# Reordered sums and entries, and output-projection weights loaded as pieces over 128 partitions, in a hybrid attention decoder step

## The chip, the cores and the metric

The kernel runs on one core of a Trainium2 chip. The metric is device time in microseconds (us) for one execution of the whole program, the median of three runs. The engines are TensorE (PE, with its weight loads shown as PEld), VectorE (DVE), ScalarE (ACT), GpSimd (POOL) and SyncE (SP); each takes its instructions strictly in the order in which the program lists them and waits on semaphores. SP issues most transfers; the core has 16 DMA engines.

## The reference

One step of a two-layer decoder for 512 prompt tokens and 32 sample tokens, all float32. Layer 0 mixes tokens by sparse attention with three branches, layer 1 by a matrix LSTM; each is followed by a gated feed-forward network with a causal convolution. What the change touches is the output projection of layer 0 and the two matrix products of both feed-forward networks:

```python
    return o @ w_out, kv[:, :, :4], win[:, T - w_keep:]        # attention: (T, 1024) @ (1024, 1024)

def conv_ffn(h, buf, w_up, conv_w, conv_b, w_down):
    T = h.shape[1]
    u = h @ w_up                                               # (T, 1024) @ (1024, 8192)
    full = jnp.concatenate([buf.astype(u.dtype), u], axis=1)
    c = conv_b + sum(conv_w[j] * full[:, j:j + T] for j in range(CONV_W))
    y = jax.nn.gelu(c[..., :D_FF], approximate=True) * c[..., D_FF:]
    return y @ w_down, full[:, T:]                             # (T, 4096) @ (4096, 1024)
```

Around each stand RMS norms and a residual add: `xp = xp + rmsnorm(yp, g1)`, then `conv_ffn(rmsnorm(xp, g2), ...)`, then the next norm and add.

## The kernel before

All 544 tokens are worked on together, features on the partitions. A tile such as HT (the normed input) or OT (the attention's output, in the same memory as HT) is 128 partitions by 8 feature blocks by 544 tokens; a half h of the tokens is 272 columns. Weights stream through a ring of four slots (`R`, in the tile `ring`); a slot holds 1024 rows by 256 columns of a weight matrix as 128 partitions by 8 blocks by 256.

Most large products are done by a seven-product scheme for 2 by 2 blocks (Strassen's, in Winograd's form). With weight blocks a11, a12, a21, a22 and token blocks b11, b12, b21, b22, DVE forms four weight sums s1 to s4 and four token sums t1 to t4, PE multiplies seven pairs (number 1: a11 with b11, 2: a12 with b21, 3: s4 with b22, 4: a22 with t4, 5: s1 with t1, 6: s2 with t2, 7: s3 with t3; the up stage numbers them otherwise), and ACT and DVE copy and add the results out of PSUM. So PE waits for a slot's load, then for its sums, then for a free bank.

The order on every engine is written by hand, and no scheduler changes it. Counts of semaphores are taken from tables such as `A_SUMS`, the order in which the projection's weight sums are made; a table and the code that issues the work must agree.

The output projection: four column quarters p of 256 columns, each in one ring slot (`W_AO + p`). SP loads a slot by four transfers, one for each of four head groups of 256 weight rows: 64 partitions (the 64 features of a head) by 4 heads by 256 columns. The loads of quarters 0 and 1 are issued when earlier attention work has left their slots, quarters 2 and 3 when PE has finished the attention's values (the wait on `s_spv`, PE's line 1020). Quarter 0 is used first, by plain products (`out_part`, line 3169) that fill gaps between the last pieces of attention work; then six groups of seven products follow (`out_group`, line 3199): half 0 of quarters 1, 2, 3 and half 1 of quarters 0, 1, 2; the rest is plain again (line 3226). DVE makes the sums of a quarter in `out_sums` (line 4044) and the adds of a group in `out_adds` (line 4063), between them the gathers of squares for the norm (`gather`, line 3962).

The feed-forward network: the up product's first column group is entered by `first_sums` on PE (line 3260), whose five products need the second half's normed tokens. DVE makes these in `token_sums`: `scaled` (line 4022) writes one block of 272 columns to HT, line 4384 turns the first four blocks into t1 in place, two at a time, line 4388 makes t2 and line 4391 t3 and t4. PE's waits follow the five steps of `steps`. In the down product, DVE makes weight sums (`weight_sums`, lines 4369 to 4375) and sums of hidden tokens (`hidden_sums`, lines 4400, 4401, 4404) by turns; PE starts on hidden block 2 (`kg` 2) after blocks 0 and 1.

Of the kernel before, what the change touches and what calls it, by code (L numbers as in the profile page):

```python
# [33 lines left out]
HEADS, GROUPS, HPG, HD = 16, 4, 4, 64  # L34
# [7 lines left out]
RING = 4  # L42
# [109 lines left out]
A_PRODUCTS = (1, 2, 5, 6, 7, 3, 4)  # L152
A_ADDS = ("c11", "u2", "u4", "u3", "c22", "c12", "c21")
A_READER = {2: "c11", 3: "c12", 4: "c21", 6: "u2", 7: "u3"}
A_SUMS = [(1, x) for x in ("s3", "s1", "s2", "s4")] + [(0, "s3"), (0, "s1")]
A_SUMS += [(p, x) for p in (2, 3) for x in ("s3", "s1", "s2", "s4")] + [(0, "s2"), (0, "s4")]
A_TOKENS = ("t1", "t2", "t3", "t4")
APR, AEV, AAC, ASU, AXS = 7 * Q_GROUPS + 14, 7 * Q_GROUPS, 2 * Q_GROUPS + 2, 4 * Q_GROUPS + 8, 4
PR0, EV0, AC0, SU0, XB0 = ([n + a, 2 * n + a + w] for n, a, w in ((APR, 36, 0), (AEV, 42, 28), (AAC, 12, 0),
# [7 lines left out]
def normed(idx, h):  # L167

    return 8 * NRM_ORDER.index((idx, h))
# [75 lines left out]
QUAD_BANKS = ((0, 1, 7, 2), (3, 4, 5, 6))  # L245
QUAD_PARTS = (1, 2, 6, 7, 5, 3, 4)

Q_LOADS, AO_LOADS = 4, 4


def freed(k):
# [14 lines left out]
def trunk(nc, A, O, at, n_const):  # L266
    ctx = ExitStack()
    with ctx:
# [16 lines left out]
        R = ring[:, :].rearrange("p (s k c) -> p s k c", s=RING, k=KT)  # L285
# [112 lines left out]
        P1T = [RT[:, 0:HALF], RT[:, HALF:T]]  # L398
# [2350 lines left out]
        def _(sp):  # L2749
# [38 lines left out]
            for k in range(4):  # L2788
                kk = W_AO + k
                sp.wait_ge(s_mm, freed(kk - RING))  # L2790
                if k < 2:
                    sp.wait_ge(s_jp, TURN["k", NP2 - 1, 1, 3] + 1)
                else:
                    sp.wait_ge(s_spv, NB)
                for gp in range(2):
                    for g2 in range(2):
                        sp.dma_start(R[64 * g2:64 * g2 + 64, kk % RING, 4 * gp:4 * gp + 4, :],
                                     w_out_rows[2 * gp + g2, :, :, k * 256:(k + 1) * 256].rearrange("h d c -> d h c"))\
                            .then_inc(s_w[kk % RING], 16)

            for c in range(2):
# [76 lines left out]
        def _(pe):  # L2878
# [363 lines left out]
            def ffn(l):  # L3242
# [24 lines left out]
                t1 = lambda k: HT[:, k, HALF:T]  # L3267
                t2, t3, t4 = (lambda k: XS[:, 0, k, :]), (lambda k: XS[:, 1, k, :]), (lambda k: XS[:, 2, k, :])

                def first_sums(l, blocks, su, bank):  # L3270

                    a21, s4, s2, s3, a22 = blocks
                    steps = ((2, a21, t1, su + 2, s_xs, XB0[l] + 5 * l + 1), (6, s4, b22, su + 4, s_nrm, normed(2 + 4 * l, 1) + 8),
                             (4, s2, t2, su + 3, s_xs, XB0[l] + 5 * l + 3), (1, s3, t3, su + 1, s_xs, XB0[l] + 5 * l + 4),
                             (5, a22, t4, su + 4, s_xs, XB0[l] + 5 * l + 5))
                    for n, (j, lhs, rhs, sums, tokens, count) in enumerate(steps):
                        pe.wait_ge(s_su, sums)
                        pe.wait_ge(tokens, count)
                        if l:
                            pe.wait_ge(s_soe, 9 + n)  # L3280
                        later = (lambda k: pe.wait_ge(s_xs, XB0[l] + 5 * l + 2) if k == 2 else None) if j == 2 else None
                        product(bank(j), lhs, rhs, True, True, later).then_inc(s_pr, 1)

                def deep_products(s, n):

# [283 lines left out]
        def _(act):  # L3569
# [201 lines left out]
            def ffn(l):  # L3771
# [56 lines left out]
                for g in range(FU):  # L3828
                    if g // 2 in DEEP:
                        if g % 2 == 0:  # L3830
                            deep(g // 2)
                        continue
                    u = FU * l + g
                    if g:
                        newest(g - 1)
                    order = ((0, 1, P1T), (1, 2, Q7T), (2, 3, Q5T)) if g else ((0, 1, P1T), (2, 4, Q5T), (1, 7, Q7T))
                    for j, done, dst in order:
                        act.wait_ge(s_pr, PR0[l] + 7 * u + done)
                        copy(dst[g % 2], PS[:, (7 * g + j) % 8, 0:HALF]).then_inc(s_ac, 1)
                    if g:  # L3840
                        gelu(g - 1)
# [70 lines left out]
        def _(dve):  # L3912
# [156 lines left out]
            def before_first_ffn():  # L4069
# [3 lines left out]
                out_tokens(1)  # L4073
                out_adds(0, A_ADDS)
                gather(1, 0, range(1, 2))
                out_sums(0, ("s3", "s1"))
                out_sums(2, ("s3", "s1", "s2", "s4"))
                out_adds(1, A_ADDS)
                gather(1, 0, range(2, 4))
                out_sums(3, ("s3", "s1", "s2", "s4"))  # L4080
                out_sums(0, ("s2", "s4"))
                out_adds(2, A_ADDS[0:6])
                gather(1, 0, range(4, 6))
                out_adds(2, A_ADDS[6:7])
# [292 lines left out]
            def token_sums(l):  # L4377

                b11, b12, b21, b22 = HT[:, 0:4, 0:HALF], HT[:, 0:4, HALF:T], HT[:, 4:8, 0:HALF], HT[:, 4:8, HALF:T]
                x = 2 + 4 * l  # L4380
                for k in (0, 2):
                    scaled(x, 1, range(k, k + 2))
                    dve.wait_ge(s_nrm, normed(x, 1) + k + 2)
                    tt(b12[:, k:k + 2], b12[:, k:k + 2], b11[:, k:k + 2], sub).then_inc(s_xs, 1)
                scaled(x, 1, range(4, 8))
                dve.wait_ge(s_nrm, normed(x, 1) + 8)
                dve.wait_ge(s_xs, XB0[l] + 5 * l + 2)
                tt(XS[:, 0], b12, b22, sub).then_inc(s_xs, 1)
# [23 lines left out]
            def ffn(l):  # L4412
# [293 lines left out]
                dve.wait_ge(s_ul, 2 * FU * (l + 1))  # L4706
                hidden_sums(l, 0, ("second",))
                hidden_sums(l, 1, ("second",))
                for part in range(2):
                    weight_sums(l, FU + 2, part)  # L4710
                hidden_sums(l, 2, ("first", "second"))
                for part in range(2):
                    weight_sums(l, FU + 3, part)
                hidden_sums(l, 3, ("first", "second"))
# [340 lines left out]
```

## Time and profile before

| | us |
|---|---|
| median of the runs (lowest to highest) | 2047.05 (2045.99 to 2047.7) |
| the profiled execution's own time | 2045.94 |
| its span, first to last instruction | 2044.2 |
| PE busy | 2002.7 |
| PEld busy | 1680.5 |
| DVE busy | 1621.0 |
| ACT busy | 628.1 |
| POOL busy | 294.3 |

The page says how long each engine was busy in the span. The list of waits says who waited for whom and how long; a wait for several things is put down to the last of them. Engines in order of time show where an instruction starts and, in square brackets, how long its engine had been idle and what ended that. A float32 matmul stands there as two instructions. The durations of matmuls overlap: the next starts before the last has drained.

### The profile page before, as it was taken

What the parts mean: (1) busy time and instruction counts of PE and PEld (TensorE: products, weight loads), DVE (VectorE), ACT (ScalarE), POOL (GpSimd) and SP (SyncE); (2) the same over time, 40 slices, a digit from 0 to 9 for tenths busy, and PEclk for the clock granted to TensorE, in tenths of its full rate; (3) what the DMA queues carried; (4) which work ended last, traced back from release to release, by engine and by line L of the source; (5) the groups of instructions that cost most, each with busy time, mean ns of one, the idle gap of its engine ahead of it and who ended that gap; (6) DMA issues with size and microseconds to landing.
All of it is one profiled execution on the core that took longest, in us unless ns stands there. A gap on an engine that the chain in (4) does not pass through costs nothing.

```text
span 2044.2 us, 36503 instructions
## 1 busy us (share of the span) xinstructions
PE 2002.7 (98%) x13158; PEld 1680.5 (82%) x13158; DVE 1621.0 (79%) x4016; ACT 628.1 (31%) x1523; POOL 294.3 (14%) x583
## 2 busy tenths in 40 slices
PE   8999999998899999999999999999999999999998
PEld 7856777787789999998898775778899999988997
DVE  6456997776899999999686785664899999997665
ACT  3016886653322222222000320543322223220002
POOL 1002000000022222222000100420122233230001
PEclk9999999999999999999999999999999999999999
DMA  9228204995336766664355424243366666643544
GB/s 229 64 60 263 72 2 132 259 289 115 125 80 158 162 156 153 145 151 118 105 164 195 152 83 104 65 122 121 121 139 146 145 155 151 158 125 111 157 145 161
DMA packets 313220, 284.04 MB, mean 139 GB/s; under 512 B 44082, under 2 KB 294170, under 8 KB 312274
## 3 DMA queue, kind: packets, MB, share of 16 engines
q1 hardware_dynamic: 275426, 234.60, 40.1%
q0 software_dynamic: 37616, 47.12, 12.1%
q8 instruction: 106, 1.74, 0.3%
q14 instruction: 72, 0.59, 0.1%
HBM read 251.15 MB, written 24.16 MB: 135 GB/s over the span
## 4 chain that ended last, share of the span: by engine, by line
PE 90%; DVE 4%; ACT 2%; DMA 1%; issue 1%; SPq 1%; DVEq 0%; ACTq 0%
PE PS L3260 18%; PE PS L3306 17%; PE PS L3315 15%; PE PS L3486 6%; PE PS L1929 3%; PE PS L3032 2%; PE PS L1721 2%; PE PS L3011 2%; PE PS L831 2%; PE PS L903 2%; PE PS L1800 2%; PE PS L818 2%; PE PS L851 2%; PE PS L1673 2%; PE PS L3199 1%
## 5 line engine op out<-in xcount | busy, mean ns | idle before, releaser
L4464 DVE SCALAR_TENSOR_TENSOR arena<-arena,CW 128x560 f32<-128x560 f32 x256 | 192.4, 795 | 1.0 <-ACT arena L3785 1.0
L5011 POOL COPY arena<-arena 128x16 f32<-128x16 f32 x128 | 71.9, 682 | 377.4 <-DVE arena L4420 319.0
L3785 ACT ACTIVATE arena<-arena,CB,CW 128x560 f32<-128x560 f32 x128 | 102.0, 845 | 46.5 <-DVE arena L4449 44.2
L3315 PE MATMUL PS<-arena,CONST 128*128 128x272 f32 x448 | 111.8, 392 | 0.0
L3315 PE MATMUL PS<-arena 128*128 128x272 f32 x448 | 111.8, 392 | 0.0
L3260 PE MATMUL PS<-arena,ring 128*128 128x272 f32 x448 | 111.3, 392 | 0.0
L3315 PE MATMUL PS<-arena,ring 128*128 128x272 f32 x448 | 107.4, 393 | 0.1
L3315 PEld LDWEIGHTS PS<-arena,ring 128*128 128x128 f32 x448 | 85.0, 190 | 18.4 <-DVE arena L4420 1.0
L3260 PEld LDWEIGHTS PS<-arena,ring 128*128 128x128 f32 x448 | 85.1, 190 | 17.5
L3315 PEld LDWEIGHTS PS<-arena,CONST 128*128 128x128 f32 x448 | 85.1, 190 | 17.5
L3306 PE MATMUL PS<-XT 128*128 128x136 f32 x672 | 96.1, 279 | 0.0
L3315 PEld LDWEIGHTS PS<-arena 128*128 128x128 f32 x448 | 81.0, 190 | 13.2
L3306 PE MATMUL PS<-HT,ring 128*128 128x136 f32 x672 | 91.5, 279 | 0.0
L3809 ACT ACTIVATE arena<-PS 128x272 f32<-128x272 f32 x56 | 22.4, 400 | 221.8 <-PE PS L3315 221.8
L3306 PEld LDWEIGHTS PS<-HT,ring 128*128 128x128 f32 x672 | 86.1, 190 | 2.2
L3306 PEld LDWEIGHTS PS<-XT 128*128 128x128 f32 x672 | 86.2, 190 | 0.0
L3790 ACT ACTIVATE arena<-arena 128x560 f32<-128x560 f32 x64 | 42.9, 671 | 121.1 <-DVE arena L4464 121.1
L3260 PE MATMUL PS<-arena,CONST 128*128 128x272 f32 x304 | 75.3, 393 | 0.4 <-DVE CONST L4373 0.4
L3260 PE MATMUL PS<-arena 128*128 128x272 f32 x304 | 74.6, 392 | 0.0
L5005 POOL COPY arena<-arena 128x16 f32<-128x16 f32 x128 | 73.5, 829 | 4.1 <-DVE arena L4464 4.0
L1161 ACT ACTIVATE arena<-arena 128x128 f32<-128x128 f32 (+3 forms) x128 | 70.7, 560 | 4.4 <-DVE arena L1315 4.4
L903 PE MATMUL PS<-arena 128*128 128x256 f32 x256 | 67.0, 386 | 2.1 <-DVE arena L1384 1.8
(711 smaller groups left out, 4920.5 us busy)
## 6 DMA issues: line engine op xcount, KB each, us to landing
ring<-in_w_ffn_up SPq DMA_DIRECT2D x64, 1024.0 KB, 8.3
ring<-in_w_ffn_down SPq DMA_DIRECT2D x32, 1024.0 KB, 5.2
ring<-in_w_ffn_down SPq DMA_DIRECT2D x80, 256.0 KB, 3.3
ring<-in_cache_nsa_kv SPq DMA_DIRECT2D x128, 128.0 KB, 5.9
arena<-in_cache_nsa_kv SPq DMA_DIRECT2D x56, 256.0 KB, 6.8
ring<-ring POOLq DMA_DIRECT2D x28, 512.0 KB, 6.6
ring<-in_w_ml_in SPq DMA_DIRECT2D x12, 1024.0 KB, 5.7
arena<-in_cache_nsa_win SPq DMA_DIRECT2D x16, 512.0 KB, 6.7
```

Of the source, the lines that this page charges most:

```text
L903: last = mm(PS[:, 2 + c, 0:256], W1[:, c, a_, :], CT[:, (16 * n + 8 * b + a_) % 3, :, c, :], start=(a_ == 0), stop=(a_ == 7))
L1161: last = nc.scalar.activation(PB[:, u % 6, cols], SB[:, u % 4, cols], ACT.Exp, scale=-1.0, bias=ST[:, p % 4, 0, m, g2:g2 + 1], accum_out=S ...
L1929: last = mm(PS[:, bank, 0:HALF], R[:, r, k, (m % 2) * P:(m % 2 + 1) * P], turned_heads(k)[:, half(h)], start=(k == 0), stop=(k == KT - 1))
L3260: last = mm(PS[:, bank, 0:HALF], lhs[:, k, :], rhs(k), start=(first and k == 0), stop=(done and k == 3))
L3306: last = mm(PS[:, bank, place * q:place * q + q], lhs[:, k, :], rhs[:, k, :], start=(opens and k == 0), stop=(k == 1), skip_group_check=True)
L3315: last = mm(dst, lhs[:, k, :], rhs(k), start=False, stop=(k == 3), skip_group_check=True)
L3486: last = mm(PS[:, bank, cols], lhs[:, k, :], rhs(k), start=(kg == 0 and k == 0 and j in (1, 2, 7, 4)), stop=(kg == 3 and k == 1 and j in ( ...
L3785: nc.scalar.activation(CV[:, 2 * (g % 2) + ag, :], U[:, 2 * (g % 2) + ag, 2:562], ACT.Identity, bias=cb[:, l, n:n + 1], scale=cw[:, l, 2, ...
L3790: nc.scalar.activation(CV[:, 2 * (g % 2), :], CV[:, 2 * (g % 2), :], ACT.Gelu_apprx_tanh)\
L4464: v.scalar_tensor_tensor(out=c, in0=U[:, 2 * (g % 2) + ag, tap:tap + 560], scalar=cw[:, l, tap, n:n + 1], in1=c, op0=ALU.mult, op1=ALU.add)\
L5005: g_.tensor_copy(U[:, 2 * (g % 2) + ag, 514:562].rearrange("p (b s) -> p b s", b=NB)[:, :, 0:2], UB[:, n, :].rearrange("p (b r) -> p b r", ...
L5011: g_.tensor_copy(ULS[:, n, :].rearrange("p (b r) -> p b r", b=NB), u[:, 514:562].rearrange("p (b s) -> p b s", b=NB)[:, :, 4:6])
```

## The change

Five things are done.

1. The projection's slots are loaded by eight transfers instead of four (`AO_LOADS`): one for each pair of head groups and each of the four head places. A transfer's target is 128 partitions by 256 columns; its source is 2 groups by 64 rows by 256 columns, the two groups lying 256 weight rows apart.
2. The projection's weight sums are made in the order of quarters 1, 2, 3, 0, the first two of quarter 3 between adds of the second group.
3. PE's first two steps in `first_sums` change places, so that the product of s4 with b22 comes first and waits for b22 block by block; the counts on `s_soe` and ACT's count for its copy of the third bank (4 becomes 5) follow.
4. In `token_sums`, DVE scales blocks 4 to 7 ahead of 0 to 3.
5. In the down stage, the first two hidden sums of block 2 come ahead of the weight sums of slot 2.

```diff
-A_SUMS = [(1, x) for x in ("s3", "s1", "s2", "s4")] + [(0, "s3"), (0, "s1")]
-A_SUMS += [(p, x) for p in (2, 3) for x in ("s3", "s1", "s2", "s4")] + [(0, "s2"), (0, "s4")]
+A_SUMS = [(p, x) for p in (1, 2, 3, 0) for x in ("s3", "s1", "s2", "s4")]
...
-Q_LOADS, AO_LOADS = 4, 4
+Q_LOADS, AO_LOADS = 4, 8
...
                 for gp in range(2):
-                    for g2 in range(2):
-                        sp.dma_start(R[64 * g2:64 * g2 + 64, kk % RING, 4 * gp:4 * gp + 4, :],
-                                     w_out_rows[2 * gp + g2, :, :, k * 256:(k + 1) * 256].rearrange("h d c -> d h c"))\
+                    for h in range(HPG):
+                        sp.dma_start(R[:, kk % RING, 4 * gp + h, :],
+                                     w_out_rows[2 * gp:2 * gp + 2, h, :, k * 256:(k + 1) * 256])\
                             .then_inc(s_w[kk % RING], 16)
...
+                def b22_arrives(k):
+
+                    if k:
+                        pe.wait_ge(s_nrm, normed(2 + 4 * l, 1) + k + 1)
+
+                def t1_arrives(k):
+
+                    if k == 2:
+                        pe.wait_ge(s_xs, XB0[l] + 5 * l + 2)
+
                 def first_sums(l, blocks, su, bank):
 
                     a21, s4, s2, s3, a22 = blocks
-                    steps = ((2, a21, t1, su + 2, s_xs, XB0[l] + 5 * l + 1), (6, s4, b22, su + 4, s_nrm, normed(2 + 4 * l, 1) + 8),
+                    steps = ((6, s4, b22, su + 4, s_nrm, normed(2 + 4 * l, 1) + 1), (2, a21, t1, su + 2, s_xs, XB0[l] + 5 * l + 1),
...
-                            pe.wait_ge(s_soe, 9 + n)
-                        later = (lambda k: pe.wait_ge(s_xs, XB0[l] + 5 * l + 2) if k == 2 else None) if j == 2 else None
-                        product(bank(j), lhs, rhs, True, True, later).then_inc(s_pr, 1)
+                            pe.wait_ge(s_soe, (10, 9, 11, 12, 13)[n])
+                        product(bank(j), lhs, rhs, True, True, {6: b22_arrives, 2: t1_arrives}.get(j)).then_inc(s_pr, 1)
...
-                    order = ((0, 1, P1T), (1, 2, Q7T), (2, 3, Q5T)) if g else ((0, 1, P1T), (2, 4, Q5T), (1, 7, Q7T))
+                    order = ((0, 1, P1T), (1, 2, Q7T), (2, 3, Q5T)) if g else ((0, 1, P1T), (2, 5, Q5T), (1, 7, Q7T))
...
-                out_sums(0, ("s3", "s1"))
                 out_sums(2, ("s3", "s1", "s2", "s4"))
-                out_adds(1, A_ADDS)
+                out_adds(1, A_ADDS[0:5])
+                out_sums(3, ("s3", "s1"))
+                out_adds(1, A_ADDS[5:7])
                 gather(1, 0, range(2, 4))
-                out_sums(3, ("s3", "s1", "s2", "s4"))
-                out_sums(0, ("s2", "s4"))
+                out_sums(3, ("s2", "s4"))
+                out_sums(0, ("s3", "s1", "s2", "s4"))
...
+                scaled(x, 1, range(4, 8))
                 for k in (0, 2):
                     scaled(x, 1, range(k, k + 2))
-                    dve.wait_ge(s_nrm, normed(x, 1) + k + 2)
+                    dve.wait_ge(s_nrm, normed(x, 1) + 4 + k + 2)
                     tt(b12[:, k:k + 2], b12[:, k:k + 2], b11[:, k:k + 2], sub).then_inc(s_xs, 1)
-                scaled(x, 1, range(4, 8))
...
                 hidden_sums(l, 1, ("second",))
+                hidden_sums(l, 2, ("first",))
                 for part in range(2):
                     weight_sums(l, FU + 2, part)
-                hidden_sums(l, 2, ("first", "second"))
+                hidden_sums(l, 2, ("second",))
```

On SP, at the end of the attention's cache loads, the projection's weights (the third row here) before. A row is a line, the target, the source and the target's shape.

```order
L732 DMA ring<-in_cache_nsa_kv 128x256
L2797 DMA ring<-in_w_nsa_out 64x4x256 x16
L2802 DMA WG<-in_w_ml_in 128x8x8 x2
L2811 DMA arena<-in_state_ffn_conv 16x8x128 x8
L2827 DMA ring<-in_w_ffn_up 128x8x256 x4
```

And now:

```order
L731 DMA ring<-in_cache_nsa_kv 128x256
L2796 DMA ring<-in_w_nsa_out 128x1x256 x32
L2801 DMA WG<-in_w_ml_in 128x8x8 x2
L2810 DMA arena<-in_state_ffn_conv 16x8x128 x8
L2826 DMA ring<-in_w_ffn_up 128x8x256 x4
```

Sixteen transfers over 64 partitions became thirty-two over 128; the loads behind them keep their places.

On DVE, in the projection behind the first group's adds, before: rows of 128x512 are weight sums, rows of 128x136 adds, the row of 128x272 the gathers.

```order
L4044 TENSOR_TENSOR arena<-ring 128x512 x4
L4044 TENSOR_TENSOR arena<-arena,ring 128x512
L4044 TENSOR_TENSOR arena<-ring,arena 128x512
L4063 TENSOR_TENSOR arena<-arena,PS 128x136 x2
L4063 TENSOR_TENSOR arena<-arena 128x136
L4063 TENSOR_TENSOR arena<-arena,PS 128x136
L4063 TENSOR_TENSOR arena<-arena 128x136
L4063 TENSOR_TENSOR arena<-arena,PS 128x136 x2
L3962 TENSOR_TENSOR arena<-arena 128x272 x2
L4044 TENSOR_TENSOR arena<-ring 128x512 x2
```

And now:

```order
L4052 TENSOR_TENSOR arena<-ring 128x512 x2
L4052 TENSOR_TENSOR arena<-arena,ring 128x512
L4052 TENSOR_TENSOR arena<-ring,arena 128x512
L4071 TENSOR_TENSOR arena<-arena,PS 128x136 x2
L4071 TENSOR_TENSOR arena<-arena 128x136
L4071 TENSOR_TENSOR arena<-arena,PS 128x136
L4071 TENSOR_TENSOR arena<-arena 128x136
L4052 TENSOR_TENSOR arena<-ring 128x512 x2
L4071 TENSOR_TENSOR arena<-arena,PS 128x136 x2
L3970 TENSOR_TENSOR arena<-arena 128x272 x2
```

Two of the four first sums (quarter 0's) left their place ahead of quarter 2's, and the first two sums of quarter 3 moved up past two adds and the gathers.

On DVE, at the entry of the first up stage (XT, NG and RR are the stream, the gains and the norm's factor), before:

```order
L3988 RECIPROCAL RR<-RT 128x272
L4022 SCALAR_TENSOR_TENSOR HT<-XT,NG,RR 128x272 x2
L4384 TENSOR_TENSOR HT<-HT 128x2x272
L4022 SCALAR_TENSOR_TENSOR HT<-XT,NG,RR 128x272 x2
L4384 TENSOR_TENSOR HT<-HT 128x2x272
L4022 SCALAR_TENSOR_TENSOR HT<-XT,NG,RR 128x272 x4
L4388 TENSOR_TENSOR arena<-HT 128x1088
```

And now:

```order
L3996 RECIPROCAL RR<-RT 128x272
L4030 SCALAR_TENSOR_TENSOR HT<-XT,NG,RR 128x272 x6
L4394 TENSOR_TENSOR HT<-HT 128x2x272
L4030 SCALAR_TENSOR_TENSOR HT<-XT,NG,RR 128x272 x2
L4394 TENSOR_TENSOR HT<-HT 128x2x272
L4397 TENSOR_TENSOR arena<-HT 128x1088
```

The four scalings of blocks 4 to 7 moved from the end of the chain to its head; the same ten instructions stand ahead of the sum for t2 (the last row).

## Rows read from the trace of the kernel before

**Rows 1.** The page, part 1: engine, busy us, share, instructions.
```profile
span 2044.2 us, 36503 instructions
PE 2002.7 (98%) x13158; PEld 1680.5 (82%) x13158; DVE 1621.0 (79%) x4016; ACT 628.1 (31%) x1523; POOL 294.3 (14%) x583
```
**Rows 2.** Waits of PE, 455 to 600 us: us in total, times, longest.
```profile
PE PS L3199 <- issue: 1.2, 2, 0.7
PE PS L3199 <- DMA ring<-in_w_nsa_out: 0.8, 1, 0.8
```
**Rows 3.** PE in order of time, 466 to 520 us: start, us, what.
```profile
474.98 2.10 PE L3169 MATMUL PS<-HT,ring 128*128 128x272 f32 x8
...
493.17 0.42 PE L1020 MATMUL PS<-arena 32*32 32x128 f32 x8
...
501.55 2.12 PE L3199 MATMUL PS<-HT,ring 128*128 128x136 f32 x16 [0.75 <-DMA ring<-in_w_nsa_out]
504.12 3.02 PE L3199 MATMUL PS<-arena 128*128 128x136 f32 x24 [0.45 <-issue]
...
508.83 2.02 PE L3199 MATMUL PS<-HT,ring 128*128 128x136 f32 x16
511.58 3.02 PE L3199 MATMUL PS<-arena 128*128 128x136 f32 x24 [0.74 <-issue]
...
516.48 2.02 PE L3199 MATMUL PS<-HT,ring 128*128 128x136 f32 x16
```
**Rows 4.** Line 2797, SP's issues: ns min/median/max, first and last start.
```profile
L2797 SPq DMA_DIRECT2D ring<-in_w_nsa_out x16: 595/616/668, 466.3 to 498.7; - x16
```
**Rows 5.** Waits of SP, 440 to 580 us.
```profile
SPq L2827 <- PE PS L3199: 25.6, 3, 12.6
```
**Rows 6.** Two stretches: us, PE, PEld, DVE, ACT, POOL busy, PEclk, DMA, GB/s.
```profile
496.00:504.00 8.00, 6.92 (x58) 6.51 (x56) 6.32 (x15) 1.72 (x7) 0.00 (x0) 1.00 1.12 221
1231.50:1235.50 4.00, 4.00 (x11) 1.77 (x10) 3.61 (x19) 0.00 (x0) 0.00 (x0) 1.00 1.06 354
```
**Rows 7.** GB/s in 40 slices: 466 to 476, 493 to 506, 1231.5 to 1235.5 us.
```profile
GB/s 0 0 0 0 0 0 0 106 131 328 373 197 229 242 233 188 205 238 229 250 205 217 201 213 242 205 193 209 250 213 193 258 197 233 225 184 197 217 250 221
...
GB/s 0 0 0 0 0 25 0 69 195 334 262 239 274 214 199 205 230 205 189 208 236 214 246 205 202 199 189 221 205 211 199 236 205 202 199 246 167 110 116 49
...
GB/s 205 225 266 266 399 358 338 389 338 389 410 348 440 369 369 410 369 379 410 369 389 389 348 410 358 348 348 358 338 358 338 348 358 338 348 358 358 338 338 358
```
**Rows 8.** DVE in order of time, 480 to 580 us: sums of quarters 0 and 2.
```profile
501.52 2.50 DVE L4044 TENSOR_TENSOR arena<-ring 128x512 f32<-128x512 f32 x4
```
**Rows 9.** PE in order of time at the first up entry.
```profile
566.19 2.07 PE L3260 MATMUL PS<-HT,arena 128*128 128x272 f32 x8 [0.56 <-DVE HT L4022]
568.10 3.83 PE L3260 MATMUL PS<-arena 128*128 128x272 f32 x16
```
**Rows 10.** DVE in order of time at the first up entry.
```profile
564.31 1.74 DVE L4022 SCALAR_TENSOR_TENSOR HT<-XT,NG,RR 128x272 f32<-128x272 f32 x4
566.08 1.29 DVE L4388 TENSOR_TENSOR arena<-HT 128x1088 f32<-128x1088 f32 x1
```
**Rows 11.** PE in order of time at the first down start.
```profile
964.51 2.00 PE L3260 MATMUL PS<-arena,ring 128*128 128x272 f32 x8
967.00 2.07 PE L3260 MATMUL PS<-HT,arena 128*128 128x272 f32 x8 [0.49 <-issue]
```
**Rows 12.** DVE in order of time at the first down start.
```profile
962.95 0.69 DVE L4369 TENSOR_TENSOR arena<-ring 128x512 f32<-128x512 f32 x1 [4.19 <-PE PS L3260]
...
965.61 1.28 DVE L4400 TENSOR_TENSOR HT<-arena 128x1088 f32<-128x1088 f32 x1
```
**Rows 13.** The page, part 6: issues, KB each, us from issue to landing.
```profile
ring<-in_w_ffn_down SPq DMA_DIRECT2D x80, 256.0 KB, 3.3
```
**Rows 14.** Two stretches ahead of the projection, columns as in Rows 6.
```profile
482.00:485.00 3.00, 1.26 (x29) 0.53 (x18) 1.74 (x6) 1.27 (x2) 0.00 (x0) 0.97 0.01 3
484.80:488.20 3.40, 3.40 (x13) 2.77 (x14) 1.42 (x3) 0.59 (x1) 0.00 (x0) 0.50 0.02 5
```

## The prediction, made before the changed kernel was run

> **What bounds the kernel now.** I read the page first: TensorE (PE) is busy for 2002.7 of 2044.2 us [rows 1]. So there is little to win anywhere, about 41 us of gaps in all, and the change must be judged gap by gap. Then the list of waits, which shows who caused the gaps: in the stretch that holds the output projection, PE waited 0.8 us once for the projection's weights and 1.2 us in two places that the list calls issue [rows 2]. Then PE in order of time through the projection [rows 3]: the reader is to see six groups of seven products, the second of which starts at 501.55 after a DMA, stops again at 504.12, the third at 508.83, which stops at 511.58, and the fourth at 516.48. One product is eight rows' matmuls and about 0.93 us, so a group runs 6.5 us unhindered. What PE really loses at a stop is the distance from where the matmuls before would have ended: 504.12 - (501.55 + 1.86) = 0.71 us and 511.58 - (508.83 + 1.86) = 0.89 us. Then the DMA side: the sixteen issues of the weights [rows 4], what SP itself waits for afterwards [rows 5], the rates of transfers [rows 6] and, in slices, when their bytes move [rows 7].
>
> **The projection's sums.** The stop at 504.12 ends when VectorE (DVE) has finished four sums of 0.69 us that began at 501.52, the load of slot 2 having landed [rows 8]: two of them belong to quarter 0, which nobody needs yet. The changed order puts quarter 2's sums first, so s1 of quarter 2 is ready at about 501.5 + 1.3 = 502.8, ahead of the product that wants it at 503.4: 0.71 us gone. The third group's s1 now comes in the middle of the adds, ahead of two adds and two gathers; that saves the third group's 0.89 us if slot 3 is there in time. What comes late instead: the adds of the third group, for which the fourth group's first product waits, stand behind all four sums of quarter 0 (2.8 us), which costs some 0.3 us. If the loads cost the same, this part is worth 0.71 + 0.89 - 0.3 = 1.3 us.
>
> **The up entries.** Before, PE runs the product of s4 with the block b22 from 566.19 and the next product from 568.10 [rows 9]; t2, which that product needs, was ready at 566.08 + 1.29 = 567.37 [rows 10]. The DVE chain up to t2 (eight scalings, two subtractions) keeps its length, only its order changes, and PE, which now runs the product with b22 while the scalings come (from 562.6, when ACT has emptied the two state banks, to 564.5) and then the two halves with t1, arrives at 567.2 and waits for t2. Wake-up is 0.14 us, as from 566.05 (the scalings end) to 566.19. So the product starts at 567.51 and 0.59 us is won. The second layer has the same pattern; twice 0.59 is 1.2 us. Three edits here I cost at nothing: ACT's copy of the second block now waits for one product more (about 2 us), which is covered until DVE reads it some 6 us later; the two s_soe counts that change places wait for copies that run in those same microseconds; DVE's wait on t1 follows directly behind its writer, a gap of 0.03 us between 566.05 and 566.08.
>
> **The down start.** PE stops at 967.00, when the products before end at 964.51 + 1.83 = 966.34: 0.66 us [rows 11]. It waits for the first hidden sum of block 2, which stands behind weight sums that could not start before 962.95, while DVE stood idle for 4.19 us [rows 12]. Ahead of them, it runs in that idle time. Both layers: 1.3 us. Nothing is late next: the second sum is needed two products later.
>
> **The loads.** This is the term that decides. Before, a slot is four DMAs of 256 KB over 64 partitions; now it is eight of 128 KB over 128. SP issues one in about 0.616 us [rows 4], so 16 more are 9.9 us of SP, covered by the 25.6 us that SP later waits for PE at the up weights [rows 5]; the small loads of gates and conv state behind them slide, and are needed only 40 us later. Slot 2 before: SP is released by L1020 at 493.6, and PE starts on the data at 501.55 [rows 3].
> How fast the new pieces move no row shows. Rows give this: the old 64-partition pieces keep the queues full and move only 221 GB/s; two loads of 128 partitions, with the same 1 KB rows, move 354 [rows 6], with slices up to 440 [rows 7]. So the outer shape, not the bytes, sets the rate. And the new piece has an awkward one: its target counts 128 partitions, but its source counts two groups, 262144 elements apart, then 64 rows; it cannot be written as one run of 128. All big loads of this program count 16 or more outermost on both sides. If a transfer is dealt to the 16 engines by its outermost index, the new pieces run on two.
> Bounds: on all 16, the piece is issue-bound, eight issues of 0.62 us, and slot 2 lands within about 1 us of before on either side (256 KB lands 3.3 us after issue [rows 13]). On two of 16, at the old pieces' pace, 221/16 = 13.8 GB/s each, a slot of 1.049 MB takes 38 us; at the best slice, 440/16 each, 19.1 us. I take two engines, because the source has two outermost places to deal out, and 390 GB/s / 16 = 24.4 GB/s each, between mean and best slices, as two engines share with nobody: 21.5 us a slot, against about 4.8 before.
> [...]
>
> The sum, all in the same clock as [rows 3]:
> - Slot 0: bytes start at 467.75, the eighth slice of 0.25 us [rows 7], end 21.5 later at 489.25. From a slot's last byte to PE's start I reckon 1.2 us (before, slots 2 and 3 ran from 495.3 to about 505 [rows 7], so slot 2 was through at 500.2; PE started at 501.55, 0.14 of it the wake-up). So it lands at 490.45. PE wants it at 474.98 [rows 3]: a new stop of 15.5 us. DVE likewise waits for slot 1 (511.95) with the last head copies behind it.
> - L1020 therefore ends at 493.6 + 15.5 = 509.1, and only then are slots 2 and 3 issued; before, their bytes started at 495.3, 1.7 us after it: now 510.8. Slot 1's end at 467.75 + 43.0 = 510.75, so the two engines never rest.
> - Slot 3 lands at 510.8 + 43.0 + 1.2 = 555.0. The third group started at 508.83: it is 46.2 us late.
> [...]
> - Entries and down starts: -1.2 - 1.3.
> Sum: 46.2 + 0.5 - 2.5 = +44.2 us. On the profiled execution's 2045.94 us (span 2044.2, and 1.7 around it) that is 2090.1; the median shown, 2047.05, lies 1.1 higher, so I say 2091.
>
> **The rivals.**
> A, not slower: the pieces run on all 16 engines. For it speaks that every big load now does and that 128 partitions move faster; against it the two-fold source. Then -1.3 for the projection (bounds -2.3 and 0, by when slots 2 and 3 land) - 2.5 = -3.8: 2043.2. About 0.2% (4 us) is what a measurement here can tell from no change, so A would be half faster, half the same. It decides as soon as slot 0 lands before 475.
> B: two engines, but at the old pieces' pace of 13.8 GB/s: bytes end at 467.75 + 4 x 38 = 619.8, slot 3 lands at 621, the third group is 112 us late: about 2157. Against it: 64 partitions are slow as a shape, not as engines.
> C, that the reorderings do nothing because DVE, not PE, sets the pace in the up stage: DVE is there over nine tenths busy, but PE does not wait once from 600 to 960, so a lead is kept; without the gains the forecast is 2.5 us higher.
>
> **How the numbers follow.** Two engines at about the rate taken: 0.81. With 440/16 each, slot 3 lands at 508.4 + 38.2 + 1.2 = 547.8, total 2084; with 354/16 (23.7 us a slot), 563.8, total 2100. With a few microseconds for the clock and for C: 2081 to 2104, the likeliest case's own range. A: 0.15, B: 0.03, the rest 0.01. As 2 in 10 may be left out, the range stands. Faster 0.07, same 0.09 (A and small costs), slower 0.84.
>
> **What would show it.** Right: new stops of PE before the first L3169 row (some 15 us) and before the second and third group, each ended by the weights; a mean DMA share near 2/16 in this stretch; slots 21 us apart; SP's wait for L1020 longer. The reorderings: no stop at the second s1, the up entry's third product 0.6 us behind the second, and no stop between the first products of blocks 2 in the down stage. Wrong: the first L3169 row at its old place, and landings of 3 us; then A holds and only the reorderings remain.

## The result, and the profile after

The changed kernel takes 2101.38 us (median of five runs, 2100.03 to 2102.8), beside 2046.48 us for the kernel before on the same chip: a ratio of 1.0264, 95% interval [1.0253, 1.0275], so 54 us slower (52 to 56; the two medians as they stand lie 54.9 apart). The forecast was 2091, with a range of 2081 to 2104. The direction, the place and the mechanism of the loss were as forecast; its size was 10 us short, and some of the small terms of the reorderings missed.

The page of the changed kernel, parts 1 and 4 (the profiled execution itself took 2102.8 us):

```profile
span 2101.0 us, 36518 instructions
PE 2015.4 (96%) x13158; PEld 1692.1 (81%) x13158; DVE 1621.3 (77%) x4016; ACT 629.1 (30%) x1523; POOL 291.9 (14%) x583
...
PE 87%; DVE 4%; SPq 3%; DMA 3%; ACT 2%; issue 1%; DVEq 0%; ACTq 0%
```

Beside [rows 1] the span is 56.8 us longer, of which PE is busy for 12.7: most of the loss is standing still. SPq and DMA hold 3% each of the chain that ended last.

The waits of PE from 440 to 680 us (engine, line waited for, us in total, times, longest), which answer to [rows 2]:

```profile
PE PS L3198 <- DMA ring<-in_w_nsa_out: 31.7, 3, 14.5
PE PS L3168 <- DMA ring<-in_w_nsa_out: 17.1, 1, 17.1
```

That is 48.8 us for the projection's weights, where [rows 2] had 0.8. PE in order of time shows where, against [rows 3] (L3168 was L3169, L3198 was L3199, L1019 was L1020):

```profile
494.70 4.00 PE L3168 MATMUL PS<-HT,ring 128*128 128x272 f32 x8 [17.07 <-DMA ring<-in_w_nsa_out]
...
513.89 0.42 PE L1019 MATMUL PS<-arena 32*32 32x128 f32 x8
...
518.20 4.00 PE L3198 MATMUL PS<-HT,ring 128*128 128x136 f32 x16 [3.17 <-DMA ring<-in_w_nsa_out]
...
541.71 4.00 PE L3198 MATMUL PS<-HT,ring 128*128 128x136 f32 x16 [14.00 <-DMA ring<-in_w_nsa_out]
...
565.91 4.00 PE L3198 MATMUL PS<-HT,ring 128*128 128x136 f32 x16 [14.50 <-DMA ring<-in_w_nsa_out]
...
575.29 2.02 PE L3198 MATMUL PS<-HT,ring 128*128 128x136 f32 x16
```

Read the four stops as landings of slots 0, 1, 2 and 3: they lie 23.5, 23.5 and 24.2 us apart, so after the first row PE's work between them no longer matters. The third group, at 508.83 before, starts at 565.91. Of these 57.1 us, 2.65 were there ahead of the first load: PE was ready for slot 0 at 494.70 - 17.07 = 477.63, and before at 474.98, behind work that the change does not touch. So 54.4 us are the loads' doing.

The rate and the clock, in stretches with the columns of [rows 6]:

```profile
477.60:494.70 17.10, 0.04 (x3) 0.00 (x0) 1.36 (x12) 2.05 (x5) 0.00 (x0) 0.56 0.14 45
...
565.90:569.70 3.80, 3.79 (x17) 3.79 (x17) 3.70 (x8) 1.57 (x5) 0.00 (x0) 0.50 0.32 88
...
571.00:573.00 2.00, 2.00 (x17) 2.00 (x16) 1.93 (x5) 0.27 (x1) 0.00 (x0) 0.84 0.10 28
573.00:576.00 3.00, 3.00 (x29) 3.00 (x28) 2.27 (x8) 0.00 (x0) 0.00 (x0) 1.00 0.03 5
```

In the first row, where PE stands and nothing but the new pieces moves, a share of 0.14 of 16 engines is 2.2 engines, and they move 45 GB/s, 22.5 each if they are two. Before, the same bytes moved at 221 GB/s [rows 6]. The granted clock stands at 0.50 when PE starts again, and is back at 1.00 only in the last row. SP's issues of the weights, with the columns of [rows 4], and then its wait for L1019, in the list of waits:

```profile
L2796 SPq DMA_DIRECT2D ring<-in_w_nsa_out x32: 504/2849/3533, 468.9 to 554.0; - x32
```

```profile
SPq L2793 <- PE PS L1019: 4.8, 1, 4.8
```

An issue that took 0.616 us takes 2.85 in the median: SP itself is held by the transfers, from 468.9 to past 554.

### The profile page after: what moved, and what is told of

Its sections match the earlier page's. It is cut to its first block, busy times and chain, and to the rows that moved or that the text cites. A ratio compares the mean times of both kernels' runs of the same rounds, so it can differ in the third digit from the quotient of the medians.

```text
span 2101.0 us, 36518 instructions
## 1 busy us (share of the span) xinstructions
PE 2015.4 (96%) x13158; PEld 1692.1 (81%) x13158; DVE 1621.3 (77%) x4016; ACT 629.1 (30%) x1523; POOL 291.9 (14%) x583
## 4 chain that ended last, share of the span: by engine, by line
PE 87%; DVE 4%; SPq 3%; DMA 3%; ACT 2%; issue 1%; DVEq 0%; ACTq 0%
PE PS L3259 17%; PE PS L3314 17%; PE PS L3323 14%; PE PS L3494 6%; PE PS L1928 3%; PE PS L3010 3%; SPq L2796 3%; PE PS L3031 2%; PE PS L1720 2%; PE PS L830 2%; PE PS L1799 2%; PE PS L902 2%; PE PS L817 2%; PE PS L850 2%; PE PS L1672 2%; PE PS L3043 1%
## 5 line engine op out<-in xcount | busy, mean ns | idle before, releaser
L3323 PEld LDWEIGHTS PS<-arena,CONST 128*128 128x128 f32 x448 | 85.1, 190 | 17.5
L3259 PEld LDWEIGHTS PS<-arena,ring 128*128 128x128 f32 x448 | 85.1, 190 | 17.5
L3817 ACT ACTIVATE arena<-PS 128x272 f32<-128x272 f32 x56 | 22.4, 400 | 220.5 <-PE PS L3323 220.5
```

Source lines behind the costliest of these rows:

```text
L3259: last = mm(PS[:, bank, 0:HALF], lhs[:, k, :], rhs(k), start=(first and k == 0), stop=(done and k == 3))
L3323: last = mm(dst, lhs[:, k, :], rhs(k), start=False, stop=(k == 3), skip_group_check=True)
```

## The experiments

**The theory**: a transfer is dealt to as many DMA engines as its outermost count allows; the new pieces count two groups there, so two engines carry the projection's weights, and this makes the whole loss, while the reorderings give a little back. **The rivals**: that more and smaller issues are slow; that a 128-partition target filled from anything but one run of rows is slow; that the reorderings have a part in the loss, or do nothing.

**1. The reorderings alone.** The changed kernel, with the old loads:

```diff
-Q_LOADS, AO_LOADS = 4, 8
+Q_LOADS, AO_LOADS = 4, 4
...
-                    for h in range(HPG):
-                        sp.dma_start(R[:, kk % RING, 4 * gp + h, :],
-                                     w_out_rows[2 * gp:2 * gp + 2, h, :, k * 256:(k + 1) * 256])\
+                    for g2 in range(2):
+                        sp.dma_start(R[64 * g2:64 * g2 + 64, kk % RING, 4 * gp:4 * gp + 4, :],
+                                     w_out_rows[2 * gp + g2, :, :, k * 256:(k + 1) * 256].rearrange("h d c -> d h c"))\
```

> The changed kernel with the old loads of the output projection (four of 256 KB over 64 partitions a slot), so the three reorderings alone. Theory (the loads cost all, the reorderings give a little): 3.8 us faster than before, about 2042.7, as the forecast's sum has it (1.3 projection, 1.2 up entries, 1.3 down starts); no stop of PE at the second group's s1. The changed kernel's trace bounds it from below: from the fourth group to the last transposes its shift against before fell from 58.8 to 56.9, so at least 1.9 without the projection's part. Rival C (the reorderings do nothing): within 1 us of before. Rival (the reorderings have a part in the loss): slower than before.

Measured: 2044.9 us, ratio 0.9984 [0.9975, 0.9993], 3.3 us faster than before (1.4 to 5.1). The loads hold the whole loss; that the reorderings have a part in it falls, and so does the rival that they do nothing. But the trace does not show all of the forecast's parts. PE in the projection:

```profile
500.59 2.12 PE L3198 MATMUL PS<-HT,ring 128*128 128x136 f32 x16 [0.72 <-DMA ring<-in_w_nsa_out]
502.55 2.94 PE L3198 MATMUL PS<-arena 128*128 128x136 f32 x24
...
507.18 2.02 PE L3198 MATMUL PS<-HT,ring 128*128 128x136 f32 x16
509.04 3.00 PE L3198 MATMUL PS<-arena 128*128 128x136 f32 x24
513.49 1.19 PE L3198 MATMUL PS<-HT,arena 128*128 128x136 f32 x8 [1.45 <-DVE arena L4071]
...
515.45 2.02 PE L3198 MATMUL PS<-HT,ring 128*128 128x136 f32 x16
```

Both stops at s1 are gone: 502.55 follows 500.59 by 1.96 us and 509.04 follows 507.18 by 1.86, where [rows 3] have 2.57 and 2.75. That is 0.61 + 0.89 = 1.50 us won. Then PE stands 1.45 us at 513.49, in the third group's product with s4, for an add on DVE. DVE at that time:

```profile
510.49 1.29 DVE L4052 TENSOR_TENSOR arena<-ring 128x512 f32<-128x512 f32 x2
511.81 0.69 DVE L4052 TENSOR_TENSOR arena<-arena,ring 128x512 f32<-128x512 f32 x1
512.53 0.69 DVE L4052 TENSOR_TENSOR arena<-ring,arena 128x512 f32<-128x512 f32 x1
513.14 0.49 DVE L4071 TENSOR_TENSOR arena<-arena,PS 128x136 f32<-128x136 f32 x2
```

The first three rows are the four sums of quarter 0, 2.65 us long; the add c11 behind them empties the bank that the s4 product writes. So the projection's part is worth 0.1 us: from the first group to the fourth 22.23 us (493.22 to 515.45), where before it took 22.34 (from 494.14, where the first group starts behind L1020, to 516.48 [rows 3]). The entries and down starts give 1.9 more in this trace. That makes 2.0 us, less than the 3.3 of the times but within their interval.

**2. The new loads alone**, the same two edits made the other way round in the kernel before.

> The kernel before with the new loads alone (eight of 128 KB over 128 partitions a slot), the old orders everywhere. Theory: all of the loss and what the reorderings gave on top, so 54.9 + 2 to 4 = 57 to 59 us slower than before, 2103 to 2106; slots land 23.5 to 24.2 us apart at 45 GB/s. Rival (the reorderings have a part in the loss, as DVE's sums stand in another order while slots come late): less than 54 us slower.

Measured: 2103.79 us, ratio 1.0272 [1.0258, 1.0286], so 55.7 us slower (52.8 to 58.6), with the time inside the expected one and the loss 1.3 us short of it. The landings, in the trace's order of time:

```profile
493.80 3.81 PE L3169 MATMUL PS<-HT,ring 128*128 128x272 f32 x8 [17.47 <-DMA ring<-in_w_nsa_out]
...
517.29 3.57 PE L3199 MATMUL PS<-HT,ring 128*128 128x136 f32 x16 [3.74 <-DMA ring<-in_w_nsa_out]
540.79 4.00 PE L3199 MATMUL PS<-HT,ring 128*128 128x136 f32 x16 [15.08 <-DMA ring<-in_w_nsa_out]
564.32 3.99 PE L3199 MATMUL PS<-HT,ring 128*128 128x136 f32 x16 [14.70 <-DMA ring<-in_w_nsa_out]
```

23.5 us each, as in the changed kernel, with every order as it was.

**3. As many and as small pieces, but 64 rows outermost.** The changed kernel, with

```diff
-                    for h in range(HPG):
-                        sp.dma_start(R[:, kk % RING, 4 * gp + h, :],
-                                     w_out_rows[2 * gp:2 * gp + 2, h, :, k * 256:(k + 1) * 256])\
+                    for g2 in range(2):
+                        for h in (0, 2):
+                            sp.dma_start(R[64 * g2:64 * g2 + 64, kk % RING, 4 * gp + h:4 * gp + h + 2, :],
+                                         w_out_rows[2 * gp + g2, h:h + 2, :, k * 256:(k + 1) * 256].rearrange("h d c -> d h c"))\
```

> The changed kernel with eight loads of 128 KB a slot over 64 partitions, two heads each, whose source and target both count 64 rows outermost; as many issues of the same size as in the changed kernel, and the same 1 KB rows. Theory (the outermost count of two deals the transfer to two engines): all engines carry it, slots as fast as before to within an issue or two, so 2042 to 2045. Rival Q (the smaller and more numerous pieces are what is slow, SP's issues blocking at 2.8 us each): SP is blocked here as there, about 2100.

Measured: 2045.92 us, ratio 0.9987 [0.9977, 0.9996], a microsecond over the theory's range and 54 below the rival's time. Thirty-two issues of 128 KB cost next to nothing here; that they are the cause falls.

**4 to 6. The same target, with 16, 4 and 8 places outermost in the source.** The target stays at 128 partitions, the rows at 1 KB, the pieces at 128 KB, eight to a slot; only how many outermost places the 128 rows come from changes, and with 8 and 16 also how far apart they lie (with 4 places, 262144 elements, as with the two of the changed kernel). The rows land in another order than the products expect, so these three kernels project with permuted weights, and only their times are used. For 4:

```diff
-                        sp.dma_start(R[:, kk % RING, 4 * gp + h, :],
-                                     w_out_rows[2 * gp:2 * gp + 2, h, :, k * 256:(k + 1) * 256])\
+                        n = 4 * gp + h
+                        sp.dma_start(R[:, kk % RING, n, :],
+                                     w_out_rows.rearrange("g h d c -> (g h) d c")[n // 2:16:4, 32 * (n % 2):32 * (n % 2) + 32, k * 256:(k + 1) * 256])\
```

For 8 the slices are `[n // 4:16:2, 16 * (n % 4):16 * (n % 4) + 16]`, for 16 `[0:16, 8 * n:8 * n + 8]`.

> The changed kernel with the same targets (128 partitions, 1 KB rows, eight pieces of 128 KB a slot), but each piece's source counts 16 heads of 8 rows instead of 2 groups of 64 rows; the weights' rows come in another order, so the projection computes with permuted weights. Theory (two outermost places, two engines): 16 engines, a slot bound by its issues, 5 us or a little more, no stop at the first projection product, 2042 to 2046. [...]

> As e4_src16, but each piece's source counts 4 heads of 32 rows (permuted weights again). Theory (as many engines as outermost places, 22.4 GB/s each): four engines, about 90 GB/s, 11.7 us a slot. Slot 0 then lands some 5.8 us late, L1019 ends so much later, slot 3 lands at 501.1 + 2 x 11.7 + 1.2 = 525.7 where the third group began at 508.8: 16.9 late, and with -3.1 (the reorderings as measured) and 0.5 of clock about 14 us slower than before, 2058 to 2066. Rival (two is a special case, a source of more than two outermost places runs on all engines): as e1_reorder, 2043 to 2046.

> As e4_src16, but each piece's source counts 8 heads of 16 rows (permuted weights). Theory: eight engines, at most 179 GB/s, 5.9 us a slot, so slot 0 is there in time, slot 2 lands 1 us later than before and slot 3 without a stop: 0 to 2 us over e1_reorder, 2043 to 2047, with the rate in the stretch of slots 2 and 3 below that of e4_src16. Rival (four or eight outermost places still share few engines): well above 2055.

Measured: with 16 places 2043.69 us, ratio 0.9981 [0.9972, 0.999]; with 4 places 2063.76 us, 1.0080 [1.0065, 1.0096]; with 8 places 2047.49 us, 0.9994 [0.9985, 1.0004]. The first two lie in what the theory expected, the third a half microsecond over it, and with four places it is 16 us slower where the theory said about 14. Each rival is out by far more: with 16 places the kernel is 58 us faster than the changed kernel, so the 128-partition target is not slow in itself, and with 4 it is 19 us slower than experiment 1, so two is no special case. The rate in a full stretch of each, for 4, 8 and 16 places (columns as in [rows 6]):

```profile
505.00:510.00 5.00, 1.96 (x17) 1.76 (x16) 1.54 (x5) 0.00 (x0) 0.00 (x0) 1.00 0.27 90
```

```profile
505.00:510.00 5.00, 2.81 (x25) 2.61 (x24) 2.43 (x7) 0.00 (x0) 0.00 (x0) 1.00 0.54 178
```

```profile
500.00:505.00 5.00, 4.15 (x36) 3.95 (x35) 3.81 (x8) 1.74 (x5) 0.00 (x0) 1.00 0.64 199
```

With 2 (the changed kernel), 4 and 8 places the rate is 45, 90 and 178 GB/s and the share 0.14, 0.27 and 0.54 (2.2, 4.3 and 8.6 engines): 22.3 to 22.5 GB/s for each place, the pace of one engine. From 2 to 4 places the rate doubles at the same distance between places, so the distance is not the cause. With 16 it stops growing, at 199; SP's issues, one in 0.6 us, allow some 218 (131 KB / 0.6 us) and are the likely limit there. SP's issues in the same order, 4, 8 and 16 (ns min/median/max):

```profile
L2797 SPq DMA_DIRECT2D ring<-in_w_nsa_out x32: 529/1312/1832, 466.0 to 517.1; - x32
```

```profile
L2797 SPq DMA_DIRECT2D ring<-in_w_nsa_out x32: 596/596/747, 472.8 to 509.4; - x32
```

```profile
L2797 SPq DMA_DIRECT2D ring<-in_w_nsa_out x32: 537/598/1544, 467.9 to 504.5; - x32
```

An issue's median falls from 2.85 to 1.31 to 0.60 us: SP is held only where the engines are clearly slower than it. With 8 places a piece needs 0.74 us by its rate (131 KB / 178 GB/s), and its issue still takes 0.60. So its long issues are a consequence, not a cause.

At 2, 4 and 8 places the runs agree with the theory. A target of 128 partitions alone does not make a load fast: the pieces over 128 partitions with two groups outermost moved 45 GB/s at a share of 0.14, and the loads over halves, with 64 rows outermost each, 181 at 0.62 (experiment 3, 500 to 505 us), which makes the kernel some 55 us faster.

**7 and 8. Slots 2 and 3, or slots 0 and 1, alone on two engines**, the other two with the loads of experiment 3 (for slots 0 and 1 the condition is `k < 2`):

```diff
+                    if k >= 2:
                     for h in range(HPG):
                         sp.dma_start(R[:, kk % RING, 4 * gp + h, :],
...
+                    else:
+                        for g2 in range(2):
+                            for h in (0, 2):
+                                sp.dma_start(R[64 * g2:64 * g2 + 64, kk % RING, 4 * gp + h:4 * gp + h + 2, :],
...
```

> The changed kernel with the new loads for slots 2 and 3 alone; slots 0 and 1 have eight loads of 64 partitions as in e3_half8. Theory (the price is a backlog on two engines, and slots 2 and 3 begin when L1019 has ended): no stop at the first projection product; slot 2 lands at about 495 + 23.7 + 1.2 = 520, slot 3 at 544 where the third group began at 507.2 to 508.8: 35 to 37 us late, with -3 from the reorderings 32 to 35 us slower than before, 2079 to 2084. Rival (each two-engine slot costs a fixed time, so two of four are half the price): 27 us, about 2074.

> The complement of e7_late: the new loads for slots 0 and 1 alone, eight loads of 64 partitions for slots 2 and 3. Theory: slot 0 lands at 492 to 495, a stop of 15.5 to 17.1 us at the first projection product as in the changed kernel; L1019 ends that much later, at 510 to 514; slot 1's last byte comes at 516 to 518, so slot 2, issued at 510 to 514, shares the two engines with what is left of slot 1 and lands within 5 us behind it; the second group is 17 to 22 us late, slot 3 costs nothing, and with -3 from the reorderings the kernel is 14 to 19 us slower than before, 2062 to 2067. Rival (each two-engine slot costs a fixed time, so two of four are half the price): 27 us, about 2075.

Measured: slots 2 and 3 alone 2081.17 us, ratio 1.0163 [1.0148, 1.0179], 33 us slower, as the theory expected and not the 27 of a fixed price. Slots 0 and 1 alone 2068.87 us, ratio 1.0102 [1.0085, 1.0119], 21 us slower: between the theory's 14 to 19 and the rival's 27, so the expectation missed. The trace with slots 2 and 3 slow, and then that with slots 0 and 1 slow:

```profile
492.51 0.42 PE L1019 MATMUL PS<-arena 32*32 32x128 f32 x8
...
518.86 3.56 PE L3205 MATMUL PS<-HT,ring 128*128 128x136 f32 x16 [18.72 <-DMA ring<-in_w_nsa_out]
...
542.79 3.54 PE L3205 MATMUL PS<-HT,ring 128*128 128x136 f32 x16 [15.74 <-DMA ring<-in_w_nsa_out]
```

```profile
492.69 3.99 PE L3175 MATMUL PS<-HT,ring 128*128 128x272 f32 x8 [17.46 <-DMA ring<-in_w_nsa_out]
...
511.87 0.42 PE L1019 MATMUL PS<-arena 32*32 32x128 f32 x8
...
517.62 3.99 PE L3205 MATMUL PS<-HT,ring 128*128 128x136 f32 x16 [4.61 <-DMA ring<-in_w_nsa_out]
...
526.32 2.02 PE L3205 MATMUL PS<-HT,ring 128*128 128x136 f32 x16
528.60 3.02 PE L3205 MATMUL PS<-arena 128*128 128x136 f32 x24 [0.26 <-issue]
```

In the second, what sets the end is slot 1, whose product PE wants right behind L1019: it starts at 517.62, 5.75 us after L1019, where before 0.97 lay between them (from 493.17 [rows 3] to 494.14). My expectation had put the price at slot 2, for which PE does not wait: the second group starts at 526.32 without a stop, and the 0.26 us before 528.60 are put down to issue. The trace also gives the rest. Slot 0 costs 17.5 us, and the work from there to L1019 takes 1.0 longer than before (492.69 to 511.87, against 474.98 to 493.17). Slot 1 adds 4.8 (5.75 against 0.97). The first group, in which the granted clock is 0.50 until 521.80, takes 8.70 instead of 7.41. Together that is 24.6 us, and the fourth group starts 24.6 later than before (541.05 against 516.48). The entries and down starts win 2.2 of it back: 22.4, the difference of the two profiled executions (2068.34 and 2045.94).

**9. The stop found in experiment 1 taken away.** Experiment 1 with

```diff
-                out_sums(0, ("s3", "s1", "s2", "s4"))
-                out_adds(2, A_ADDS[0:6])
+                out_adds(2, A_ADDS[0:2])
+                out_sums(0, ("s3", "s1"))
+                out_adds(2, A_ADDS[2:4])
+                out_sums(0, ("s2", "s4"))
+                out_adds(2, A_ADDS[4:6])
```

> e1_reorder with DVE's adds moved: the first two adds of the third group ahead of quarter 0's sums, the next two between these sums' halves. Theory (in e1_reorder the 1.55 us won at the two s1 stops is lost again at 513.49, where PE waits 1.45 us for the add c11, which stands behind all four sums of quarter 0): that stop goes, 1.2 to 1.5 us faster than e1_reorder in the trace, about 4.4 us faster than before, ratio 0.998 or below. Rival (the fourth group then waits for another add or for quarter 0's s1): the same stop in another place, as e1_reorder.

Measured: 2043.92 us, ratio 0.9983 [0.9974, 0.9992]. PE in the third group:

```profile
508.62 2.02 PE L3198 MATMUL PS<-HT,ring 128*128 128x136 f32 x16
510.47 3.00 PE L3198 MATMUL PS<-arena 128*128 128x136 f32 x24
513.31 1.09 PE L3198 MATMUL PS<-HT,arena 128*128 128x136 f32 x8
...
515.17 2.02 PE L3198 MATMUL PS<-HT,ring 128*128 128x136 f32 x16
```

The stop is gone and the group takes 6.55 us instead of 8.27, as the theory said. From the first group (494.71) to the fourth it is 20.46 us, where before it was 22.34, and the entries and down starts give 2.5 more in this trace: 4.4 us, as expected. The times say 3.5 (1.6 to 5.3), and that the whole kernel gained on experiment 1 they cannot tell: the intervals of the two are nearly the same. Both are faster than the kernel before, by 0.16 to 0.17%.

## Why the prediction came out as it did

**What bounds the kernel, and the mechanism**: right. The loads decide. That the pieces would be dealt to two engines was read off the shape of the source; no row had such a transfer, so it was a choice, to which the prediction gave a chance of 0.81. Experiments 4 to 6 show it by varying that count with the target, the rows and the sizes kept. Rivals A and B fall: the pieces do not run on 16 engines (a share of 0.14 is 2.2), nor does an engine move 13.8 GB/s (22.3 to 22.5).

**The rate of an engine**: the term that was mis-sized. I took 390 / 16 = 24.4 GB/s, between the mean of the second stretch of [rows 6] and its best slices, with the argument that two engines share with nobody. Measured are 22.3 to 22.5, as one of two or of eight, close to that stretch's plain mean, 354 / 16 = 22.1. From the first byte (470.25 in the trace after, the first slice of 0.25 us in which it moves) to PE's start on slot 3 (565.91) lie 95.7 us; the forecast had 87.2, from 467.75 to 555.0. This is 8.4 us, most of the missing 10. The prediction's own alternative with 354 / 16 came out at 2100.

**The stops**: the first is 17.1 us (15.5 said), slots lie 23.5 to 24.2 us apart (21.5 said), and the third group is 54.4 us late by the loads (46.2 said). That the two engines never rest was right, as the even spacing shows.

**The clock**: right in kind, too small. The third group takes 575.29 - 565.91 = 9.38 us, though PE does not wait within it, and the granted clock is 0.50 until 571.60; unhindered it takes 6.55 (experiment 9). So 2.8 us go to the lower clock, where the second stretch of [rows 14], after a much weaker pause, has 3.40 us at 0.50 and so loses 1.7. Against the 7.65 of before this is +1.7. No run shows the forecast's term for the clock, the 0.5 in its sum, which the expectation for 4 places uses again: the runs showed 1.7 in its place, 1.2 more of the missing 10, and 1.9 with 4 places (526.41 to 535.93, so 9.52).

**SP**: I priced an issue at 0.616 us and called it covered. It took 2.85, and SP was busy with the projection's issues for nearly all of the stretch. That cost nothing beyond the engines' own time (the issues are short again, 0.60 us, with 8 places), but the price was wrong. So was one sign: SP's wait for L1020 was to be longer, and it fell from 22.0 us to the 4.8 shown above, as SP was still busy with issues when most of that wait would have run.

**The projection's sums**: wrong by an omission. The two stops at s1 went as said, worth 1.5 us in experiment 1 (1.6 said). "Costs some 0.3 us" for the late adds was measured at 1.45: I had only looked at the fourth group's first product, and not at the product with s4 two rows earlier, which waits for the add c11 to empty its bank. In the changed kernel as it stands this stop does not appear: its third group runs slower, so the adds are in time.

**The up entries**: nearly the size said, and not kept in full. After the change, PE at the first one, and then DVE:

```profile
621.39 2.10 PE L3259 MATMUL PS<-HT,arena 128*128 128x272 f32 x8 [1.16 <-ACT arena L3720]
...
624.92 1.19 PE L3259 MATMUL PS<-HT,ring 128*128 128x272 f32 x4 [0.34 <-DVE HT L4394]
626.41 3.90 PE L3259 MATMUL PS<-arena 128*128 128x272 f32 x16 [0.30 <-DVE arena L4397]
```

```profile
624.97 1.29 DVE L4397 TENSOR_TENSOR arena<-HT 128x1088 f32<-128x1088 f32 x1
```

t2 is done at 626.26 and its product starts 0.15 us later; before it started 0.73 behind t2 [rows 9, 10]. The shift, by which PE starts the same work later than before, falls there from 58.83 to 58.31, by 0.52 (0.59 said). But at the down start it is 58.83 again: 0.08 goes in the first product itself, and 0.35 in one step in the up stage, of which 0.25 are a short stop ahead of this row, for which the row before it would have ended at 926.91 + 1.83 = 928.74:

```profile
928.99 3.93 PE L3323 MATMUL PS<-arena,ring 128*128 128x272 f32 x16
```

The list of waits does not name it, but DVE was late at that moment, with an add that ended at 928.93:

```profile
928.75 0.18 DVE L4429 TENSOR_TENSOR arena<-arena,PS 128x32 f32<-128x32 f32 x1
```

In experiment 1 a stop at the same line has its cause in the list, in the second layer:

```profile
1825.92 3.93 PE L3323 MATMUL PS<-arena,ring 128*128 128x272 f32 x16 [0.63 <-DVE arena L4429]
```

So in each of the two traces one entry's gain of two was not kept, once by the list's own word to a wait for DVE, as rival C has it, and once likely so. The stops do not come from the reorderings: in experiment 2, which has none, PE stops for the same add twice in the second layer, for 0.40 and 0.62 us, and in experiment 9 both gains are kept. DVE's lead in the up stage is thinner than I took it for, and its stops come and go from one run to the next.

**The down starts**: right. PE runs through where [rows 11] has a stop of 0.66 us:

```profile
1023.34 2.00 PE L3259 MATMUL PS<-arena,ring 128*128 128x272 f32 x8
1025.17 2.00 PE L3259 MATMUL PS<-HT,arena 128*128 128x272 f32 x8
```

From 964.51 and 967.00 to these, the shift falls from 58.83 to 58.17, and as much in the second layer. Behind the second down start it is 56.85, so entries and starts together gave 2.0 us.

**The sum**: 54.4 (third group) + 1.7 (clock) - 2.0 (entries and starts, of 2.5 said) = 54.1 us, and the ratio of the times says 54. The forecast had 46.2 + 0.5 - 2.5 = 44.2.

## What to carry to other kernels

Read a transfer's pattern from the outside: here an outermost count of two in the source left two DMA engines at 22 GB/s each, though the target had 128 partitions, and a reshaped load should keep an outermost count that ran fast here: 64 on both sides in the old loads (221 GB/s) and those of experiment 3 (181), 16 in the source in experiment 4 (199). Price an unknown rate by the mean of a steady stretch, not by its best slices. When sums are moved on a shared engine, list every reader of what now stands behind them, also the products that only wait for a bank to be emptied.

## What the runs showed of the hardware that was not expected

An issue on SP takes about as long as its piece takes to move once pieces have piled up: in the median 2.85 us for 128 KB at 45 GB/s (131 KB / 45 GB/s = 2.9) and 1.31 at 90 (1.5), though the shortest took 0.50 and 0.53, and 0.60 where more engines carry it.

The share of the DMA engines does not tell how full they are across shapes. The old pieces, four heads to 64 partitions, have a share of 1.12 at 221 GB/s [rows 6], which I read as full queues and a slow shape; the pieces of eight places above have 0.54 at 178. It is not the 64 partitions as such: the pieces of experiment 3, two heads to 64 partitions, have 0.62 at 181 GB/s (500 to 505 us). Why an old piece's packets take so much longer for their bytes stays open.
